# A fused streaming-encoder layer: first stage from the transposed input, ten projections per chunk, norms taken in pairs

## The diff under test

x is read in its transposed layout, a chunk at a time (four pieces for chunk 0, two for each later one). ScalarE squares it; for chunk 0 TensorE sums the eight row blocks with float32 matmuls against a matrix of 1/1024, for the others VectorE first adds the blocks together ("tree") and one float32 matmul is left ("ms"). ScalarE's Ln and Exp give the inverse norm in all partitions, and VectorE writes hT directly ("ht"), so row tiles, transposes and their copies are gone. Each chunk now does all ten units (k 0, k 1, q 0 to 7). The blocks of k and v have storage of their own; q's eight fill the ring. The head norms are taken for two units at a time, in two banks of their own, with one Ln and one Exp over 128x832. In each engine's order the value product and its copy and the work on the next chunk's x stand ahead of the pair's norms. The bias set-up moves from after chunk 0 to after chunk 2.

```diff
-NEW_TILES = [[t for t in range(NT + 1) if (c * CH + 127) // 128 <= t < (c * CH + CH + 127) // 128] for c in range(NCH)]
+TILES = [[t for t in range(NT + 1) if c * CH < min(t * 128 + 128, NTOK) <= c * CH + CH] for c in range(NCH)]
...
+SQUARES = ((1, 0, 0, 1), (1, 1, 0, 2), (2, 0, 1, 1), (2, 1, 1, 2), (3, 0, 1, 7), (3, 1, 1, 8), (4, 0, 2, 4), (4, 1, 2, 5))
+SUMS = {(0, 3): 1, (0, 4): 2, (1, 3): 1, (1, 4): 2, (1, 9): 1, (2, 0): 2, (2, 6): 1, (2, 7): 2}
+MEANS = ((0, 5), (1, 5), (2, 1), (3, 0))
+NORMS = {(c, n): range(2 * (n - 6), 2 * (n - 5)) for c in range(2) for n in range(6, 10)}
+NORMS.update({(c, n): range(n - 4 + c, n - 3 + c) for c in range(2, 4) for n in range(4 - c, 12 - c)})
+STATIC = (("k", 0, 0), ("k", 1, 0), ("v", 0, 0), ("v", 1, 0))
...
     waiting = []
-    nt = [0]
     def unit(typ, i, c):
         step("qa", typ, i, c, banks=[bk.rot(0, 5)], blocks=[(typ, i, 0)])
-        flush()
         waiting.append((typ, i, c))
-    def flush():
-        while waiting:
-            step("qb", *waiting.pop(), banks=[bk.use(5)])
-    def turn():
-        nt[0] += 1
-        return bk.use(6 + nt[0] % 2)
-    def xb(t):
-        step("xb", t, banks=[turn()])
-    def values(t):
-        for sq in range(1 if t < NT else 2):
-            step("v", t, sq, banks=[turn()], blocks=[("v", 0, 0), ("v", 1, 0)])
-    step("gain", banks=[bk.use(0), bk.use(1)])
-    step("xa", 0)
-    for t in NEW_TILES[0]:
-        if t < 3:
-            step("xa", t + 1)
-        xb(t)
-        if t < 3:
-            values(t)
+    def mean(c):
+        step("ms", c, banks=[bk.use(7)])
+    def norms(c, ks):
+        for k in ks:
+            step("ht", c, k)
+    for p in range(4):
+        step("sq", 0, p)
+    mean(0)
+    norms(0, range(8))
     for c in range(NCH):
-        nxt = NEW_TILES[c + 1] if c + 1 < NCH else []
-        old = NEW_TILES[c][3:] if c == 0 else NEW_TILES[c]
-        for n, (typ, i) in enumerate([("k", 0), ("k", 1), ("q", 0), ("q", 1), ("q", 2), ("q", 3)]):
+        vs = [(t, sq) for t in TILES[c] for sq in range(1 if t < NT else 2)]
+        for n, (typ, i) in enumerate([("k", 0), ("k", 1)] + [("q", i) for i in range(8)]):
             unit(typ, i, c)
-            for t in nxt[n:n + 1]:
-                step("xa", t)
-            for t in old[n:n + 1]:
-                values(t)
-            if n >= 2:
-                for t in nxt[n - 2:n - 1]:
-                    xb(t)
-        if c == 0:
-            step("setup", banks=[bk.use(5)])
+            for cs, p, cw, nw in SQUARES:
+                if (cw, nw) == (c, n):
+                    step("sq", cs, p)
+            if 0 <= n - 4 < len(vs):
+                step("v", *vs[n - 4], banks=[bk.use(7)], blocks=[("v", 0, 0), ("v", 1, 0)])
+            if (c, n) in SUMS:
+                step("tree", c + 1 if (c, n) not in ((1, 9), (2, 6), (2, 7)) else c + 2, SUMS[c, n])
+            if (c, n) in MEANS:
+                mean(c + 1)
+            if (c, n) in NORMS:
+                norms(c + 1, NORMS[c, n])
+            if len(waiting) == 3:
+                step("qb", waiting.pop(0), waiting.pop(0))
+        if c == 2:
+            step("setup", banks=[bk.use(7)])
     step("toeplitz")
-    for i in range(4, 8):
-        for c in range(NCH):
-            unit("q", i, c)
-    flush()
+    step("qb", waiting.pop(0), waiting.pop(0))
...
+        xbuf = [gpf[:, 8 * CH * i:8 * CH * (i + 1)].rearrange("p (k c) -> p k c", k=8) for i in range(2)]
+        xbuf.append(arena[:, AT:AT + 8 * CH].rearrange("p (k c) -> p k c", k=8))
+        fixed = arena[:, AT + 8 * CH:AT + 8 * CH + 2048].bitcast(BF16).rearrange("p (i c) -> p i c", i=4)
...
         order, final_step = [], {}
         for si, (kind, a, banks, blocks) in enumerate(steps):
             for blk in blocks:
+                if blk in STATIC:
+                    continue
...
-        def x_load(e, t):
-            n = 128 if t < NT else 32
-            e.dma_start(out=xbuf[0:n, t % XS, :], in_=x[t * 128:t * 128 + n, :]).then_inc(x_in[t % XS], 16)
+        def x_load(e, c):
+            for p in range(2):
+                e.dma_start(out=xbuf[c % 3][:, 4 * p:4 * p + 4, :].rearrange("p k c -> p (k c)"), in_=xT[2 * c + p]).then_inc(x_in[2 * (c % 3) + p], 16)
...
-            for t in range(4):
-                x_load(e, t)
+            for p in range(4):
+                e.dma_start(out=xbuf[0][:, 2 * p:2 * p + 2, :].rearrange("p k c -> p (k c)"), in_=xT[p // 2, :, (p % 2) * 2 * CH:(p % 2 + 1) * 2 * CH]).then_inc(x0_in[p], 16)
             e.dma_start(out=pars[:, :], in_=par).then_inc(par_in, 16)
-            for t in range(4, XS):
-                x_load(e, t)
+            x_load(e, 1)
+            e.wait_ge(w_in[4], 16)
+            x_load(e, 2)
...
+            load_fixed(0)
+            e.wait_ge(x0_in[2], 16)
+            load_fixed(1)
+            for i in range(3):
                 load(i)
-            e.wait_ge(x_in[3], 16)
-            for i in range(4, RING):
+            load_fixed(2)
+            load_fixed(3)
+            for i in range(3, RING):
...
+                if kind == "sq":
+                    c, p = a
+                    if c == 0:
+                        ks = slice(2 * p, 2 * p + 2)
+                        e.wait_ge(x0_in[p], 16)
+                    else:
+                        ks = slice(4 * p, 4 * p + 4)
+                        e.wait_ge(*full(("ms", c - 1)))
+                        e.wait_ge(x_in[2 * (c % 3) + p], 16 * (2 if c == 4 else 1))
+                    e.activation(out=sqf[:, ks, :], in_=xbuf[c % 3][:, ks, :], func=AF.Square).then_inc(xsq_done, 1)
+                elif kind == "ms":
+                    c, = a
+                    b, u = banks[0]
+                    e.wait_ge(filled[b], u)
+                    if c >= 2:
+                        e.wait_ge(h_done, 8 * (c - 1))
+                    e.activation(out=rsx[:, c % 2, :], in_=pb[b][:, 0:CH], func=AF.Ln, bias=EPS).then_inc(emptied[b], 1)
+                    e.wait_ge(emptied[b], u)
+                    e.activation(out=rsx[:, c % 2, :], in_=rsx[:, c % 2, :], func=AF.Exp, scale=-0.5).then_inc(rx_done, 1)
...
                     if n_q > 4:
-                        e.wait_ge(*full(("qb",) + units[n_q - 5]))
+                        e.wait_ge(mean_full, (n_q - 5) // 2 + 1)
                     e.activation(out=sqr[:, n_q % 4, :], in_=pb[b][:, 0:CH], func=AF.Square).then_inc(sq_done, 1)
                 elif kind == "qb":
-                    b, u = banks[0]
-                    i = units.index(a) + 1
-                    e.wait_ge(filled[b], u)
-                    if i > 4:
-                        e.wait_ge(*gone(("qa",) + units[i - 5]))
-                    e.activation(out=rst[:, i % 4, :], in_=pb[b][:, 0:CH], func=AF.Ln, bias=EPS).then_inc(emptied[b], 1)
-                    e.wait_ge(emptied[b], u)
-                    e.activation(out=rst[:, i % 4, :], in_=rst[:, i % 4, :], func=AF.Exp, scale=-0.5).then_inc(rs_done, 1)
+                    n = units.index(a[0]) // 2 + 1
+                    e.wait_ge(mean_full, n)
+                    if n > 2:
+                        e.wait_ge(*gone(("qa",) + units[2 * n - 6]))
+                        e.wait_ge(*gone(("qa",) + units[2 * n - 5]))
+                    e.activation(out=rst[:, n % 2, :, :], in_=pb56[:, :, 0:CH], func=AF.Ln, bias=EPS).then_inc(mean_gone, 1)
+                    e.wait_ge(mean_gone, n)
+                    e.activation(out=rst[:, n % 2, :, :], in_=rst[:, n % 2, :, :], func=AF.Exp, scale=-0.5).then_inc(rs_done, 1)
...
+                if kind == "ht":
+                    c, k = a
+                    if c == 0 and k == 0:
+                        e.wait_ge(par_in, 16)
+                    e.wait_ge(rx_done, c + 1)
+                    e.scalar_tensor_tensor(out=hT[:, k, cols(c)], in0=xbuf[c % 3][:, k, :], scalar=gain8[:, k:k + 1], in1=rsx[:, c % 2, :], op0=ALU.mult, op1=ALU.mult).then_inc(h_done, 1)
+                elif kind == "tree":
+                    c, p = a
+                    n = 4 * (c - 1)
+                    if p == 1:
+                        e.wait_ge(xsq_done, 4 + 2 * (c - 1) + 1)
+                        e.tensor_tensor(out=sqf[:, 0:2, :], in0=sqf[:, 0:2, :], in1=sqf[:, 2:4, :], op=ALU.add).then_inc(tree, 1)
+                    else:
+                        e.wait_ge(xsq_done, 4 + 2 * (c - 1) + 2)
+                        e.tensor_tensor(out=sqf[:, 4:6, :], in0=sqf[:, 4:6, :], in1=sqf[:, 6:8, :], op=ALU.add).then_inc(tree, 1)
+                        e.wait_ge(tree, n + 2)
+                        e.tensor_tensor(out=sqf[:, 0:2, :], in0=sqf[:, 0:2, :], in1=sqf[:, 4:6, :], op=ALU.add).then_inc(tree, 1)
+                        e.wait_ge(tree, n + 3)
+                        e.tensor_tensor(out=sqf[:, 0, :], in0=sqf[:, 0, :], in1=sqf[:, 1, :], op=ALU.add).then_inc(tree, 1)
...
+                    n = units.index(a[0]) // 2 + 1
                     e.wait_ge(rs_done, n)
-                    if n == 1:
```

(174 more changed lines are left out.)

29 lines of the change are left out of this document (1 added, 28 removed).

## The program it belongs to

```python
def rmsnorm(x, gain):
    y = x * rsqrt(mean(x * x, axis=-1) + EPS)
    return y * gain

def branch_inputs(x, norm_gain, w_in, q_gain, k_gain):     # D_MODEL = 1024
    h = rmsnorm(x, norm_gain)
    q, k, v, ag, pu, pg, ma, mp = split(h @ w_in)          # 1024, 256, 256, then 5 x 1024 columns
    q = rmsnorm(q.reshape(B, N, 16, 64), q_gain)           # norm over each head of 64
    k = rmsnorm(k.reshape(B, N, 4, 64), k_gain)
    return q, k, v, ag, pu, pg, ma, mp

# then: windowed attention(q, k, v) * silu(ag) @ w_attn_br, pooled(pu) * silu(pg) @ w_pool_br,
# y = x + (sigmoid(ma) * a + sigmoid(mp) * p) @ w_out
```

## Baseline

| what | value |
|---|---|
| time, median of 3 runs | 732.9 us (731.68 to 734.65) |
| the profiled execution | 731.2 us, its span 729.7 us |
| TensorE busy | 658.8 us, 90% of the span |
| VectorE / ScalarE busy | 295.5 us (40%) / 337.2 us (46%) |
| chain that ended last | 67% TensorE, 57% in its projections (L972) |
| ScalarE, 128x416 square of a unit (L699) | 516 ns |
| ScalarE, 128x1024 (L736) | 932 ns |
| VectorE, 128x860 f32 add (L898) | 1072 ns |
| VectorE, 128x1024 scale of a row tile (L811) | 1284 ns |
| VectorE, 128x416 with a bf16 and a PSUM input (L940) | 588 ns |
| weights' transfer, 256 KB, issue to landing | 4.4 us |
| x row tile, 512 KB, issue to landing | 14.8 us |

### Profiler output for the unedited kernel

How to read it: one execution, slowest core, us unless ns; L and a number is a source line. 1 busy time by engine, 2 the same in 40 slices (tenths; PEclk the granted TensorE clock), 3 DMA queues, 4 the chain that set the end, 5 groups by cost and what they waited for, 6 DMA issues and landing times.

```text
span 729.7 us, 12247 instructions; the slowest of 8 cores (721.7 to 729.7 us)
## 1 busy us (share of the span) xinstructions
PE 658.8 (90%) x3868; PEld 347.9 (48%) x3868; DVE 295.5 (40%) x466; ACT 337.2 (46%) x596; POOL 171.5 (24%) x233
## 2 busy tenths in 40 slices
PE   3777877999999999995677999999999999999998
PEld 2444443555555555551232444444455555555554
DVE  1465553330002445454688454555552222112243
ACT  4276664883333323346776777776721111111100
POOL 3100001000006867340000122222223223223210
PEclk9999999999999999998998999999999999999999
DMA  8968758112220123130002444353367876653463
GB/s 190 243 174 116 96 150 126 30 30 36 38 44 11 22 42 44 29 49 11 1 15 37 90 73 60 58 74 59 59 132 187 184 167 143 131 106 59 71 177 149
DMA packets 36270, 64.08 MB, mean 88 GB/s; under 512 B 3665, under 2 KB 18193, under 8 KB 36210
## 3 DMA queue, kind: packets, MB, share of 16 engines
q0 software_dynamic: 17552, 31.27, 28.2%
q1 hardware_dynamic: 18656, 32.05, 16.2%
q10 hardware_dynamic: 2, 0.00, 0.0%
HBM read 82.39 MB, written 12.64 MB: 130 GB/s over the span
## 4 chain that ended last, share of the span: by engine, by line
PE 67%; ACT 11%; issue 8%; DMA 4%; POOL 4%; DVE 4%; ACTq 0%; DVEq 0%; POOLq 0%
PE psum L972 57%; DMA ring<-wts 4%; ACT ga L706 2%; PE psum L1051 2%; PE psum L1077 2%; PE psum L1081 2%; ACT arena L736 2%; ACT ga L681 2%; PE psum L1028 2%; ACT ga L708 1%; PE psum L1067 1%; POOL arena L641 1%; POOL arena L645 1%; POOL arena L649 1%; ACT arena L767 1%
## 5 line engine op out<-in xcount | busy, mean ns | idle before, releaser
L972 PE MATMUL psum<-hT,ring 128*128 128x416 bf16 x2000 | 377.9, 343 | 11.0 <-DVE hT L817 5.5
L972 PEld LDWEIGHTS psum<-hT,ring 128*128 128x128 bf16 x2000 | 193.5, 99 | 173.4 <-issue 29.1
L592 POOL DMA_DIRECT2D ring<-wts x116 | 63.4, 549 | 304.9 <-PE psum L972 291.1
L795 ACT ACTIVATE arena<-psum 128x416 bf16<-128x416 f32 x48 | 24.7, 517 | 122.1 <-PE psum L972 122.0
L736 ACT ACTIVATE arena<-psum 128x1024 bf16<-128x1024 f32 (+1 forms) x70 | 65.2, 932 | 17.9 <-PE psum L1051 15.1
L940 DVE SCALAR_TENSOR_TENSOR arena<-arena,psum 128x416 f32<-128x416 bf16 x48 | 28.2, 588 | 109.1 <-PE psum L972 109.1
L870 DVE TENSOR_TENSOR arena<-arena 128x1024 bf16<-128x1024 bf16 (+1 forms) x70 | 45.0, 648 | 51.4 <-ACT arena L736 36.4
L972 PE MATMUL psum<-ga,ring 128*128 128x416 bf16 x320 | 62.9, 339 | 0.8 <-DMA ring<-wts 0.8
L972 PE MATMUL psum<-gp,ring 128*128 128x416 bf16 x320 | 62.9, 339 | 0.0
L972 PE MATMUL psum<-qm,ring 128*128 128x416 bf16 x320 | 58.4, 339 | 0.0
L898 DVE TENSOR_TENSOR arena<-arena 128x860 f32<-128x860 f32 (+1 forms) x20 | 21.4, 1072 | 74.0 <-ACT arena L760 67.4
(11 more groups left out here) (84 smaller groups left out, 632.5 us busy)
## 6 DMA issues: line engine op xcount, KB each, us to landing
ring<-wts POOLq DMA_DIRECT2D x116, 256.0 KB, 4.4
gp<-x SPq DMA_DIRECT2D x16, 512.0 KB, 14.8
yT<-arena SPq DMA_DIRECT2D x28, 208.0 KB, 2.0
arena<-xT SPq DMA_DIRECT2D x6, 832.0 KB, 5.8
scr<-ga SPq DMA_DIRECT2D x1, 3072.0 KB, 34.1
arena<-scr SPq DMA_DIRECT2D x4, 512.0 KB, 7.8
pw_sb<-xT SPq DMA_DIRECT2D x6, 208.0 KB, 4.4
xrx<-xT SPq DMA_DIRECT2D x6, 208.0 KB, 5.0
```

The costliest lines, as they stand in the source:

```text
L592: e.dma_start(out=ring[:, i % RING, :], in_=wts[STORED.index((typ, j))]).then_inc(w_in[i % RING], 16)
L795: e.activation(out=th[:, n_m % 2, w, :], in_=pb[b][:, 0:CH], func=AF.Tanh, scale=0.5).then_inc(emptied[b], 1)
L972: ins = e.matmul(pb[b][:, 0:CH], lhsT=wb[:, kc, :], rhs=src[:, kc, cols(c)], start=(kc == 0), stop=(kc == 7))
```

## Measured

The kernel needs nearly the same time, 0.34% more.

The changed kernel takes 735.8 us (median of 20 runs, 734.5 to 736.9) against 733.4 us for the kernel before in the same session: ratio 1.0034, interval 1.0023 to 1.0045. It is 0.3% slower; the forecast was 703 us. Some executions of most kernels here fall into a slower state, in which the cores of a die show a lower granted clock: the ratios leave these out, the medians do not.

A forecast was written before the change was run, and what follows sets the result against it. TensorE was taken to bound the first stage, ending at 22 + 92 + 3 (float32 matmuls) + 8 (stalls) + 3 (half pace) = 128 to 130 us against 160: 30 us less, so 703 us, range 692 to 717.

The forecast's parts named there:

- the forecast 128 to 130: End of TensorE's first stage: 22 + 92 + 3 + 8 + 3 = 128 to 130 us, against 160 before.
- All of it on the path: First stage: its 30 us saving all shortens the kernel, as the weights for the gates are loaded early.
- The stall term: First stage: 8 us of TensorE stalls allowed, where trees and x squares delay a pair's release, with only five banks between.
- 3 us at half pace: Start of the first stage: TensorE runs its first units at half pace, which adds 3 us.
- The first unit's end near 22 us: Start of the first stage: x lands by about 12 us, k 0 is paced by eight hT products, first unit ends near 22 us.
- The work term: TensorE's first-stage work: 50 units 77.6 us, value products 15.7 us, four added float32 matmuls about 2.8 us.
- Two readings: Kernel before: the first stage's last unit ends at 160.0 us, after a 7.2 us wait for a weight block.
- TensorE's 19.3 us per chunk: First stage, per chunk: TensorE has 19.3 us of work and bounds; ScalarE about 17 and VectorE about 16 are near it.
- The forecast rival: First stage: pairs stop overlapping next units for want of banks, 25 pairs lose over 2 us each, about 745 us; slower 0.03.

## Looking back

### Why the prediction was wrong

The main cause of the measured outcome: the first stage got only 4.9 us shorter (TensorE's first gate at 153.4 us instead of 158.3 us) where nearly 30 were forecast, because TensorE waited 21.6 us in it and ran behind these waits at half pace; and a chain of transfers that the change itself moved later took the 4.9 us back and more. With only the wait on those transfers moved to the first attention gate, the kernel took 730.0 us, ratio 0.9939 to the kernel before against 1.0034 for the change as it stands: the late chain costs about 7 us. Of the 33 us between forecast and measurement the stage accounts for some 24 (153.4 against the forecast 128 to 130), the chain for about 7.

- **"All of it on the path" failed.** The forecast carried the end of the stage straight to the end of the kernel, since the gates' weights are loaded early. But a gate also waits for memory: ScalarE held the first gate until the position table was written to memory and the new k and v were sent, all in one queue of SyncE. The change moves the table's set-up from after chunk 0 to after chunk 2, so its 34 us write ran from 106 to 140 us instead of 57 to 91, the sends went out at 161 to 163 us instead of 113 to 118, and ScalarE waited 14.6 us, TensorE 5.6 us. Putting the set-up back alone gave 730.7 us, ratio 0.9951, the same as moving the wait.
- **The stall term was mis-sized.** The sum had 8 us of stalls and 3 us at half pace, and the stage ending at 128 to 130 us; the first gate came at 153.4. The first unit's end near 22 us stood. From there to the first gate TensorE waited 21.6 us (24.5 us of waits in the stage, less 2.9 while the first hT blocks came). Matmuls at half pace cost some 8 us more, added up from the rows of its timeline that are longer than at full pace (a unit 2.77 us instead of 1.41, and the like). Some 4 us went at the 21 waits themselves, because a matmul ahead of a wait takes 0.34 us where another follows after 0.18. So 34 us stand in place of 11. The work term was nearly right: 49 units at 1.41 us, 50 head means at 0.18, 18 value products at 0.87, four float32 matmuls at 0.77 and the table's 0.75 are 97 us against 95.
- **Two readings were off, by little.** The forecast took 160.0 us for the end of the stage before; the gates had begun at 158.3. It also read 7.2 us as a wait for a weight block; that is the transfer's time in the chain, and TensorE's wait for it was 4.8 us. That wait is gone in the changed kernel, as forecast.
- **Why so much idle.** The forecast compared each engine's work with TensorE's 19.3 us per chunk: 17 on ScalarE, 16 on VectorE. Nothing was overloaded: in the first 165 us VectorE is busy 75.8 and ScalarE 87.9. But in chunks 0 and 1 the next chunk's squares, sums, mean and hT products must follow one another inside the chunk, and each stands in an in-order queue behind a pair's Ln, Exp and products, so TensorE waits for a latency and not for a throughput. This is read from the timelines; the experiment with the shortened sums bears it out for one part. At the third chunk's start the last two hT products stand behind a pair that ScalarE delivers late and behind a sum (VectorE's timeline of the changed kernel, and TensorE's wait):

```profile
75.78 2.33 DVE L826 SCALAR_TENSOR_TENSOR hT<-arena,pars,ga 128x416 bf16<-128x416 f32 x4
80.16 1.21 DVE L859 SCALAR_TENSOR_TENSOR qm<-psum,pars,gp 128x416 bf16<-128x416 f32 x2 [2.05 <-ACT gp L727]
81.29 1.02 DVE L833 TENSOR_TENSOR ga<-ga 128x832 f32<-128x832 f32 x1
82.22 1.21 DVE L826 SCALAR_TENSOR_TENSOR hT<-arena,pars,ga 128x416 bf16<-128x416 f32 x2
```

```profile
83.01 1.07 PE L998 MATMUL psum<-hT,arena 128*128 128x416 bf16 x2 [4.42 <-DVE hT L826]
83.88 0.90 PE L1034 MATMUL psum<-ga,bd_bf 128*128 128x416 bf16 x2
84.57 2.98 PE L998 MATMUL psum<-hT,arena 128*128 128x416 bf16 x8
```

  The Trainium skill says in "PSUM — Partial Sum Buffer", section "Engine vs sequencer instructions", that the queues of ScalarE and VectorE are strictly first in, first out. This trace agrees: the last two hT products start only behind the pair and the sum that stand ahead of them, and TensorE waits 4.42 us.
- **The sums are the part shown.** With the wait moved and VectorE's block sums of x cut to 16 columns the kernel took 720.3 us, ratio 0.9822, against 0.9939 with them whole. So 3.65 us of adds per chunk, off TensorE, cost about 9 us over four chunks: TensorE waited 3.4 us less for the means, 3.5 us less for hT, and ran less at half pace; the first gate came 12.4 us sooner by the traces.
- **The order is not to blame.** With the pairs' norms first the kernel took 768.0 us (on VectorE alone) and 753.2 us (on all engines), in the main because one bank serves all value products and means, and its copy then stands behind a pair: TensorE's wait for these copies at the value products rose from 1.9 us to 17.9 and 11.5. With the mean of x ahead of the value product it took 733.1 us: the gap only moved. What remains with the sums short, a first gate at 142.5 us against the forecast 128 to 130, is hT waits, pair latency and half pace; it was not taken apart, and its cause stays open.
- **The forecast rival did not come about.** It had the time at about 745 us for want of unit banks, with 25 pairs losing over 2 us each (added to 703 us that would be 753 or more, so its own sum does not come out). TensorE's waits name hT, the mean, the value copies and the squares of a unit (3.3 us); 1.3 us go to a pair's Ln, and none to the products that free a unit's bank.

### What to carry to other kernels

When a step moves in the program's order, follow its result to every later wait, transfers and memory reuse included: the table's write was off the path by 40 us before and held up the first gates after. Put a wait on reused memory at the first instruction that writes that memory, not at the start of the phase: here the pool gates write none of it, and that alone is worth 7 us. And where a stage feeds itself from chunk to chunk, a sum of busy times per engine is a lower bound: walk one chunk's chain in each engine's order instead.

### What the runs showed of the hardware

A gap costs TensorE twice. The granted clock of the changed kernel over stretches of 5 us (stretch, length, TensorE's busy us and count, clock, DMA share, GB/s):

```profile
60.00:65.00 5.00, 2.95 (x18) 1.00 0.01 3
65.00:70.00 5.00, 2.60 (x6) 0.71 0.00 0
70.00:75.00 5.00, 5.00 (x32) 0.95 0.00 0
...
80.00:85.00 5.00, 1.93 (x6) 0.57 0.00 0
85.00:90.00 5.00, 5.00 (x21) 0.74 0.00 0
```

The stretches with the gaps of 3.28 and 4.42 us show 0.71 and 0.57, and behind the longer one a unit takes 2.77 us (84.57 to 87.34) instead of 1.41. The Trainium skill, "TensorE: Matmul & The Clock Gate", section "What's actually happening", names two clocks, 1.2 and 2.4 GHz. The trace agrees: 2.77/8 = 346 ns and 1.41/8 = 176 ns for 416 columns, a factor of nearly two. With the sums short the gaps were 1.57 and 1.67 us and the units behind them ran at full pace. The length of the last gap does not settle it, though. The same unit behind the same 1.34 us gap, first in the changed kernel, then in the one with the wait moved (TensorE's timelines):

```profile
51.48 0.34 PE L998 MATMUL psum<-hT,arena 128*128 128x416 bf16 x1 [1.34 <-DVE hT L826]
...
52.62 1.57 PE L998 MATMUL psum<-hT,arena 128*128 128x416 bf16 x8
```

```profile
49.78 0.34 PE L999 MATMUL psum<-hT,arena 128*128 128x416 bf16 x1 [1.34 <-DVE hT L827]
...
50.93 2.61 PE L999 MATMUL psum<-hT,arena 128*128 128x416 bf16 x8
53.33 2.25 PE L999 MATMUL psum<-hT,ring 128*128 128x416 bf16 x8
```

The unit takes 1.41 us in the one and 2.40 in the other, with nothing different in the program up to there. A single trace therefore carries an uncertainty of a microsecond or two in what half pace costs.

The table's 3 MB write takes 32.6 to 35.6 us over all the runs, wherever it stands, at about 94 GB/s. Its four reads landed after 7.8 us (median) in the kernel before and 7.7 us with the set-up put back after chunk 0, but after 17.8 us in the changed kernel, where they run at the same time as the gates' weights. Those took 8.8 us each (median from 40 to 175 us) against 4.2 in the kernel before. The Trainium skill, "DMA: Bandwidth & Descriptors", section "Issuing engines are not separate DMA queues", has transfers of all issuing engines interleave on the same 16 engines. These numbers agree with it, though no run moves the weights alone.
